# Later weight copies at the start, the output residual on VectorE, layer 0's head projections among its picks, and a last gather in two parts

## The diff under test

Four edits. At the start, the row of norm weights is loaded ahead of the constants, TensorE spreads it over the partitions without waiting for the constants, and ScalarE's four copies of it come after the first two and the last two pairs of roundings. In layer 0's output projection the residual is no longer put into PSUM by an identity matmul: VectorE adds the PSUM bank to `xo`, where ScalarE copied it before, and the projection's first chunks are placed between the last attention steps. In layer 0's expert part each projection of a head from the third on stands before a run of 8 picks and its scores behind that run, and the first four dots come ahead of head 1's `routed`. The last pick of layer 1 is gathered as two transfers of 512 KB, the `u` rows and then the `v` rows, and its weight is multiplied into the spread matrix ahead of the dot; the transposes that kept TensorE busy before it are gone.

```diff
@@ -124,7 +124,7 @@
 RESIDUAL_AT = [PICKS[0] // 2, PICKS[1] // 2]
-WARM = [8, 6]
+WARM = 8

@@ -173,18 +173,19 @@
 FIRST += rests(5, 1, 2) + [("in", KF, 1), ("begin", VF, 0), ("T", KF, 1)] + roundings(5, 3) + [("step", 4)] + rests(5, 3) + [("in", VF, 0), ("step", 5)]
-FIRST += [("begin", VF, 1), ("step", 6), ("in", VF, 1), ("step", 7), ("step", 8), ("begin out", 0), ("step", 9), ("mixT", 0)]
-FIRST += [("begin out", 1), ("step", 10), ("outs", 0, 0, 4), ("mixT", 1), ("outs", 1, 0, 2), ("outs", 0, 4, C), ("outs", 1, 2, C)]
-
-
-PART_ENDS = [[4, PICKS[0]], [2, 8, 12, PICKS[1]]]
+FIRST += [("begin", VF, 1), ("step", 6), ("in", VF, 1), ("step", 7), ("step", 8), ("mixT", 0), ("step", 9)]
+FIRST += [("outs", 0, 0, 2), ("step", 10), ("outs", 0, 2, 4), ("mixT", 1), ("outs", 1, 0, 2), ("outs", 0, 4, C), ("outs", 1, 2, C)]
+
+
+PART_ENDS = [[4, 8] + [8 * n for n in range(2, 2 * PEER_HEADS - 4)] + [PICKS[0]], [2, 8, 12, PICKS[1]]]

...

-DOTS_AHEAD = {(1, 1): 2, (1, 2): 4}
-ROUTING = [[("pq", 0), ("sc", 0), ("pq", 1), ("pq", 2), ("sc", 1), ("pq", 3), ("sc", 2), ("pq", 4), ("sc", 3), ("exp", 0),
-            ("pq", 5), ("sc", 4), ("exp", 1), ("gate", 0), ("pq", 6), ("sc", 5), ("add", 0), ("pq", 7), ("sc", 6), ("sc", 7),
-            ("gate", 1), ("add", 1)],
+DOTS_AHEAD = {(0, 1): 4, (1, 1): 2, (1, 2): 4}
+LATER = [("pq", 2), ("gate", 1), ("add", 1), ("take", 2), ("sc", 2), ("gate", 2), ("add", 2), ("exp", 1)]
+for _h in range(3, PEER_HEADS):
+    LATER += [("pq", _h), ("gate", 2 * _h - 3), ("add", 2 * _h - 3), ("take", _h), ("sc", _h), ("gate", 2 * _h - 2), ("add", 2 * _h - 2)]
+ROUTING = [[("pq", 0), ("take", 0), ("sc", 0), ("pq", 1), ("take", 1), ("sc", 1), ("exp", 0), ("gate", 0), ("add", 0)] + LATER,
            [("pq", 0), ("pt", 0), ("sc", 0), ("pq", 1), ("pq", 2), ("pt", 1), ("exp", 0), ("pt", 2), ("sc", 1), ("gate", 0),
@@ -408,6 +409,7 @@
         idx = part(PEER_HEADS * TOPK, dt=U32)
+        last_row, last_spread = part(1, dt=U32), part(OWN)

@@ -540,8 +543,8 @@
         def _(sp):
+            sp.dma_start(gain_rows, gains[0:DEPTH].rearrange("k d -> (k d)").unsqueeze(0)).then_inc(gain_in, 16)
             sp.dma_start(cf[:], consts).then_inc(consts_in, 16)
-            sp.dma_start(gain_rows, gains[0:DEPTH].rearrange("k d -> (k d)").unsqueeze(0)).then_inc(gain_in, 16)

@@ -622,6 +625,14 @@
                         s = i % SLOTS
+                        if i == sum(PICKS) - 1:
+                            rows = uv[l].rearrange("e (s d) -> (e s) d", s=2)
+                            pool.indirect_dma_start(out=slot(i)[0], out_offset=None, in_=rows,
+                                                    in_offset=bass.IndirectOffsetOnAxis(ap=last_row, axis=0)).then_inc(slot_full[s], 16)
+                            pool.indirect_dma_start(out=slot(i)[1], out_offset=None, in_=rows,
+                                                    in_offset=bass.IndirectOffsetOnAxis(ap=last_row, axis=0), element_offset=D)\
+                                .then_inc(last_v_in, 16)
+                            continue
                         pool.indirect_dma_start(out=slots[:, s * 2 * D:(s + 1) * 2 * D], out_offset=None, in_=uv[l],
@@ -746,15 +757,18 @@

-                for half in range(2):
-                    bank = bank_of("out", l, half)
-                    copy(xo[:, half * COLS:(half + 1) * COLS], bank).then_inc(mm_out, 1)
+                if l == 0:
+                    taken[0] += 2
+                else:
+                    for half in range(2):
+                        bank = bank_of("out", l, half)
+                        copy(xo[:, half * COLS:(half + 1) * COLS], bank).then_inc(mm_out, 1)
                 all_squares(2 * l + 1, [lambda half=half: act.wait_ge(mm_out, J["out", l, half] + 1) for half in range(2)])
...
                 for name, n in ROUTING[l]:
-                    if name == "add":
+                    if name == "add" or (l == 0 and name == "pq"):
                         continue
@@ -766,8 +780,8 @@
                         continue
-                    bank = bank_of(name, l, n)[:, 0:T].rearrange("p (b t) -> p b t", b=2)
-                    if name == "pq":
+                    bank = bank_of("pq" if name == "take" else name, l, n)[:, 0:T].rearrange("p (b t) -> p b t", b=2)
+                    if name == "take":
                         copy(pq_t[:, 2 * n % C:2 * n % C + 2, :], bank).then_inc(mm_out, 1)
@@ -785,22 +799,26 @@
                     i = first_pick(l) + k
+                    last = i == sum(PICKS) - 1
+                    if last:
+                        link(act.activation(last_spread, spread, ACT.Copy, scale=weight[:, k:k + 1]))
                     act.wait_ge(dot_done, i + 1)
                     link(act.activation(gates[:, k:k + 1], dots[:, k:k + 1], ACT.Gelu_apprx_tanh))
-                    ins = act.activation(gates[:, k:k + 1], gates[:, k:k + 1], ACT.Copy, scale=weight[:, k:k + 1])
-                    if i == LAST_PICK:
-                        ins.then_inc(last_gate, 1)
-                        continue
-                    link(ins)
+                    if not last:
+                        ins = act.activation(gates[:, k:k + 1], gates[:, k:k + 1], ACT.Copy, scale=weight[:, k:k + 1])
+                        if i == LAST_PICK:
+                            ins.then_inc(last_gate, 1)
+                            continue
+                        link(ins)
                     if i >= DIAGS:
                         act.wait_ge(pick_used, used_events(i - DIAGS))
-                    act.activation(diag[:, i % DIAGS, 0:width], spread, ACT.Copy, scale=gates[:, k:k + 1]).then_inc(diag_ready, 1)
+                    act.activation(diag[:, i % DIAGS, 0:width], last_spread if last else spread, ACT.Copy, scale=gates[:, k:k + 1]).then_inc(diag_ready, 1)

...
                     own = [k for k in picks_in(l, part) if ks.start <= k < ks.stop]
-                    if own and EARLY_ROUNDS[l] <= r + 1 < ROUNDS[l]:
+                    if own and own[0] == ks.start and EARLY_ROUNDS[l] <= r + 1 < ROUNDS[l]:
                         top_exps(l, r + 1)
@@ -817,15 +835,16 @@

-            for n in range(2 * DEPTH):
+            def spread_gain(n):
                 act.wait_ge(gain_spread, n + 1)
                 copy(gain[:, n // 2, n % 2 * COLS:(n % 2 + 1) * COLS], spread_bank(n)).then_inc(gain_ready, 1)
-                if n == 1:
-                    rows_hi(*H_SPLIT[0])
+
             for q, at in enumerate(H_SPLIT):
-                if q:
-                    rows_hi(*at)
+                rows_hi(*at)
                 split_hi(0, q)
+                if q % 2:
+                    spread_gain(q - 1)
+                    spread_gain(q)
             for item in FIRST:
@@ -1142,6 +1161,9 @@
                                                    in1=place[rows, 1, ks], op0=ALU.mult, op1=ALU.add)
+                if l and h == ROUNDS[1] - 1:
+                    link(ins)
+                    ins = dve.tensor_scalar(last_row, idx[:, PICKS[1] - 1:PICKS[1]], 2.0, None, ALU.mult)
                 ins.then_inc(idx_ready, 1)
@@ -1188,6 +1210,12 @@
                 k = 2 * l + 1
+                if l == 0:
+                    for half in range(2):
+                        j = J["out", 0, half]
+                        dve.wait_ge(mm_done, j + 1)
+                        to = xo[:, half * COLS:(half + 1) * COLS]
+                        dve.tensor_tensor(to, to, ps_mm[:, j % BANKS, :], ALU.add).then_inc(mm_out, 1)
                 for half in range(2):
@@ -1369,20 +1397,17 @@

-            def begin_out(half):
-
-                begun["out", half] = bank_of("out", 0, half)
-                pe.matmul(begun["out", half], ident, xo[:, half * COLS:(half + 1) * COLS], start=True, stop=False)
-
             def out_chunks(half, first, end):
...
                 w = weights("out", 0, half)
+                if first == 0:
+                    begun["out", half] = bank_of("out", 0, half)
                 for c in range(first, end):
...
                         pe.wait_ge(mix_t_ready, 1)
-                    ins = pe.matmul(begun["out", half], mix_t[:, c], w[:, c], start=False, stop=(c == C - 1))
+                    ins = pe.matmul(begun["out", half], mix_t[:, c], w[:, c], start=(c == 0), stop=(c == C - 1))
                 if end == C:
@@ -1562,11 +1587,11 @@
                     if i == LAST_PICK:
-                        warm(WARM[0])
+                        warm(WARM)
                         continue
-                    if l and k == last:
-                        warm(WARM[1])
                     pe.wait_ge(diag_ready, used_events(i))
+                    if i == sum(PICKS) - 1:
+                        pe.wait_ge(last_v_in, 16)
                     if l:
@@ -1580,22 +1605,22 @@

-            pe.wait_ge(consts_in, 16)
             skipped = ("split", "hi", "lo", "squares", "root", "rope", "abs", "lam", "logs", "log", "masks", "bias", "exp table")
             pe.wait_ge(ones_ready, 1)
```

(10 more changed lines are left out.)

## What the kernel has to compute

```python
def peer_ffn(h, w_q, sub_keys, u, v):                     # per block of 128 tokens
    q = (xb @ w_q).reshape(PEER_BLOCK, 8, 2, 128)
    s = jnp.einsum('phcd,hckd->phck', q, keys)            # 128 keys per half
    sv, si = lax.top_k(s, 16)
    cand = sv[:, :, 0, :, None] + sv[:, :, 1, None, :]    # 16 x 16 candidates
    top_s, top_pos = lax.top_k(cand, 16)                  # -> experts (row numbers)
    g = jax.nn.softmax(top_s, axis=-1)
    act = jax.nn.gelu(jnp.einsum('phkd,pd->phk', u[experts], xb))
    return jnp.einsum('phk,phkd->pd', g * act, v[experts])

def reference(x, ...):
    for l in range(2):
        h = rmsnorm(x, norm_mix[l])
        x = x + (mixer_fox_diff if l == 0 else mixer_swa)(h, ...)   # ends in "@ w_out"
        h = rmsnorm(x, norm_ffn[l])
        x = x + peer_ffn(h, peer_w_q[l], peer_sub_keys[l], peer_u[l], peer_v[l])
    return rmsnorm(x, norm_final)
```

## Baseline

| what | value |
|---|---|
| time, median of 3 | 697.23 us (696.71 to 697.6) |
| the profiled execution's own time | 702.65 us |
| span of its slowest core | 700.5 us |
| busy: PE, DVE, ACT, POOL | 476.3, 367.4, 252.2, 172.7 us |
| share of the 16 DMA engines taken by the gathers' queue | 72.4% |
| moved | 217.93 MB, 311 GB/s over the span |
| the chain that ended last | DMA 41%, PE 32%, DVE 12%, issue 8%, ACT 6% |

### Profiler output for the unedited kernel

One profiled execution on the slowest core, in us unless ns is written; L12 is line 12 of the kernel. 1 busy time (PEld: TensorE's weight loads), 2 busy tenths in 40 slices (PEclk: granted clock), 3 DMA queues, 4 the chain that ended last, 5 costly groups with the idle time before them and its releaser, 6 DMA issues.

```text
span 700.5 us, 6154 instructions; the slowest of 8 cores (686.4 to 700.5 us)
## 1 busy us (share of the span) xinstructions
PE 476.3 (68%) x1879; PEld 238.9 (34%) x1879; DVE 367.4 (52%) x951; ACT 252.2 (36%) x706; POOL 172.7 (25%) x172
## 2 busy tenths in 40 slices
PE   7999999898567476486495386386565987423333
PEld 4787656873122132132132132132121643201001
DVE  3778324762654653744743743834333438747443
ACT  4697321134242242242333332432223342524222
POOL 1000000324323223233233142152320003252420
PEclk9999999999979979979989899899999998555555
DMA  8996999979999999999999999999998999999994
GB/s 238 327 315 223 302 310 276 292 222 313 330 310 320 334 320 333 332 326 331 332 327 338 328 309 333 332 330 322 327 335 300 302 335 332 330 335 334 342 322 143
DMA packets 28930, 217.93 MB, mean 311 GB/s; under 512 B 3297, under 2 KB 3809, under 8 KB 5729
## 3 DMA queue, kind: packets, MB, share of 16 engines
q0 software_dynamic: 23040, 167.78, 72.4%
q1 hardware_dynamic: 5762, 49.70, 22.6%
q10 hardware_dynamic: 96, 0.07, 0.0%
HBM read 217.40 MB, written 0.13 MB: 311 GB/s over the span
## 4 chain that ended last, share of the span: by engine, by line
DMA 41%; PE 32%; DVE 12%; issue 8%; ACT 6%; POOL 1%; ACTq 0%; DVEq 0%; POOLq 0%
DMA slots<-uv,route 40%; PE ps_lg L1577 10%; PE ps_mm L1497 4%; PE ps_mm L1385 2%; PE ps_mm L1321 1%; ACT L789 1%; PE ps_mm L1327 1%; PE ps_lg L1572 1%; PE ps_mm L1324 1%; ACT diag L797 1%; PE ps_mm L1508 1%; ACT gates L790 1%; DVE product L1161 1%; DVE route L1134 1%; DVE route L1137 1%
## 5 line engine op out<-in xcount | busy, mean ns | idle before, releaser
L1577 PE MATMUL ps_lg<-slots,diag 128*128 128x512 f32 x508 | 252.6, 637 | 138.9 <-ACT diag L797 137.5
L1161 DVE SCALAR_TENSOR_TENSOR product<-slots,h_rows 128x1024 bf16<-128x1024 f32 x160 | 194.1, 1225 | 241.9 <-DMA slots<-uv,route 241.9
L625 POOL DMA_INDIRECT slots<-uv,route x160 | 168.2, 1051 | 453.8 <-PE ps_lg L1577 270.0
L1577 PEld LDWEIGHTS ps_lg<-slots,diag 128*128 128x128 f32 x508 | 95.0, 200 | 295.2 <-ACT diag L797 206.3
L789 ACT ACTIVATE gates<-dots 128x1 f32<-128x1 f32 x160 | 32.0, 200 | 262.1 <-DVE product L1161 259.6
L1572 PE MATMUL ps_lg<-slots,diag 128*32 128x256 f32 x256 | 32.8, 626 | 61.8 <-ACT diag L797 61.8
L797 ACT ACTIVATE diag<-cf,gates 128x128 f32<-128x128 f32 (+1 forms) x159 | 61.2, 385 | 5.2
L790 ACT ACTIVATE gates<-gates,route 128x1 f32<-128x1 f32 x160 | 47.1, 294 | 5.2
L1572 PEld LDWEIGHTS ps_lg<-slots,diag 128*32 128x32 f32 x256 | 7.1, 141 | 86.6 <-ACT diag L797 86.4
L968 DVE TENSOR_TENSOR w_lo<-ring,w_hi 128x1024 fp32r<-128x1024 f32 x24 | 28.7, 1221 | 7.9 <-ACT w_hi L659 7.8
L659 ACT ACTIVATE w_hi<-ring 128x1024 fp32r<-128x1024 f32 x24 | 24.5, 1052 | 0.7 <-DMA ring<-w 0.7
(11 more groups left out here) (231 smaller groups left out, 516.0 us busy)
## 6 DMA issues: line engine op xcount, KB each, us to landing
ring<-w SPq DMA_DIRECT2D x13, 2048.0 KB, 11.6
ring_behind<-w SPq DMA_DIRECT2D x5, 2048.0 KB, 21.5
ring<-w SPq DMA_DIRECT2D x8, 512.0 KB, 13.4
slots<-uv,route POOLq DMA_INDIRECT x160
keys<-keys_t SPq DMA_DIRECT2D x2, 1024.0 KB, 14.5
slots<-w SPq DMA_DIRECT2D x1, 2048.0 KB, 12.9
h_t<-x_t SPq DMA_DIRECT2D x2, 512.0 KB, 7.8
xo<-x SPq DMA_DIRECT2D x1, 512.0 KB, 12.6
```

What stands on the lines that cost most here:

```text
L625: pool.indirect_dma_start(out=slots[:, s * 2 * D:(s + 1) * 2 * D], out_offset=None, in_=uv[l], in_offset=bass.IndirectOffsetOnAxis(ap=idx[ ...
L1161: dve.scalar_tensor_tensor(out=product[:, k % 2, :], in0=slot(i)[0], scalar=1.0, in1=h_rows[:], op0=ALU.mult, op1=ALU.mult, accum_out=dots ...
L1577: ins = pe.matmul(ps_lg[:, half, :], diag[:, i % DIAGS, :], slot(i)[1][:, half * COLS:(half + 1) * COLS], start=(k == 0), stop=(k == last))
```

## Timing with the edit

The kernel now needs 0.91% less time.

The changed kernel takes 693.24 us, the median of 19 executions (690.61 to 708.86). Set against executions of the kernel before on the same chips, it takes 0.9909 of their time (95% interval 0.9887 to 0.9931). On the 697.23 us of before that is 6.3 us less, with 4.8 to 7.9 as the interval, where 8.5 us were added up and 689 us forecast. The 19 executions of the kernel before that ran beside these have a median of 700.41 us. The profiled execution took 696.82 us.

A forecast was written before the change was run, and what follows sets the result against it. The prediction took DMA transfers to bound both expert parts and TensorE the start. Its terms, 4.2 + 2.0 + 1.0 + 1.3 = 8.5 us, took 697.2 to 688.7; it predicted 689 us, range 685 to 694.

The forecast's parts named there:

- a hole in the transfers of layer 0: Layer 0's expert part, 146 to 152 us, DMA share 0.30: picks added behind two projections, not six, win back 4.2 us.
- the start: Start of the kernel: first weight quarter rounded only at 11.48 us, behind a weight copy; 2 us counted as gained and kept.
- the output projection: Layer 0's output projection: two identity matmuls of about 1.0 us each go, VectorE's add is slightly longer; 1 us gained.
- the last pick: End of layer 1: with u half a transfer earlier, most of the last dot lies under v's transfer; 1.3 us gained.
- only a stretch in which they stand still can be won back: Both expert parts: transfers set the pace, so added TensorE work is free if slots come in time; idle DMA is lost.
- the claim that TensorE bounds this stage: Start of the kernel: the stage is bound by TensorE, so the 2 us won there are kept.
- The other side: Layer 0's heads: ScalarE waits about 3 us for scores, emptying gathers; 12 us lost, about 701 us; chance of slower 0.06.

## Looking back

### Why the prediction was right in its direction and too large in its size

The forecast was 8.5 us in four terms: 4.2 for a hole in the transfers of layer 0, 2.0 for the start, 1.0 for the output projection, 1.3 for the last pick. The kernel takes 0.9909 of its old time, 6.3 us less of 697.23 (4.8 to 7.9). The terms for the projection and for the start failed; the hole and the last pick came as forecast.

**Main cause of the gain: the first slots of layer 0 come free earlier.** In both versions the DMA engines are 0.99 busy in the middle of layer 0, so the step was that only a stretch in which they stand still can be won back. Before, the first adds of picks stood behind seven projections (the prediction counted six) and the first dots behind the routing of head 1; all seven slots were full at 146 to 152 us and the DMA share was 0.30 on the slowest core. Now it is 0.99. With layer 0's lists alone put back, which undoes both the interleaved projections and the dots ahead, the kernel took 696.46 us, a ratio of 0.9982 (0.9943 to 1.002) to before in place of 0.9909 (0.9887 to 0.9931): 5.1 us by the ratios, 3.2 by the medians, against 4.2 forecast.

The hole closed as forecast, but the 4.2 us were the hole of one core. Only cores 4 to 7 have it, in the kernel before and with the lists put back alike, where ScalarE and TensorE pause at 128 to 133 us. With the lists put back these cores lose 2.9 us of transfer time on the mean in it, and their mean span over the executions is 3.5 us longer than in the changed kernel; that of cores 0 to 3, which lose nothing there, is 1.5 us longer. The second difference is hardly clear of its error of 1 us, and between the kernel before and the changed one both halves gain alike, 5.3 and 5.2 us: that the lists are worth time is shown, that the hole is all they are worth is not.

Nor did the projections alone keep the slots. On core 5 of the kernel before the first dot waits for head 1's routing until 141.31, and the first diagonal matrix is done at 146.10, only 0.9 us before TensorE is through with the projections; in the changed kernel the adds start 9.8 us earlier, of which the projections moved alone could give 2.1, by an estimate from the rows, and the dots moved alone nothing.

**The projection: the step that failed.** The forecast took an identity matmul as work that costs 1 us and gives nothing. It also kept TensorE busy. Without it TensorE works 2.9 to 3.3 us of the 5 from 90 to 95 us, where it had 3.7 to 4.3, and then the granted clock falls from 1.00 (the 2.4 GHz level) to 0.50 (1.2 GHz) in the records of 95 to 100 us on four of eight cores, and to 0.71, a mean over both levels, on a fifth. The same matmul records take 3.19 us there and 1.94 where the clock stayed. The first gathers of layer 0 moved from 121.72 to 122.59 us, the mean of eight cores: 123.4 on the five with the fallen clock, 121.2 on the other three. With one useless matmul put back the clock was 1.00 on all eight and the mean 120.87. With the old order of TensorE's work and no such matmul, the clock fell on all eight cores and the mean was 124.01; so it is not the order. With the whole old projection put back, on another chip, the mean was 120.6 against 121.6. So the term was not +1.0 us but a loss of about 1 us in this stage. The Trainium skill, page "TensorE: Matmul & The Clock Gate", section "What's actually happening", says that the throttled level is the default and that activity releases it. The trace agrees: with the matmul in its place the granted clock stayed at 1.00 and the stage was not longer but 1.0 to 1.7 us shorter. With the matmul put back the whole kernel took 693.61 us, no measurable difference from 693.24: the gain is shown for the stage, and not in the total.

**The start: the other step that failed, 0.1 to 0.5 us in place of 2.0.** I read the old first rounding at 11.48 us as waiting only for a copy. The weight itself landed at 10.55 on that core, so only 0.9 us were to be had there, and the first rounding gained 1.1 us on the mean of eight cores (11.51 to 10.44). Then the claim that TensorE bounds this stage missed: near 50 us the roundings wait for a weight load on six of the eight cores, and they start at 49.73 us against 49.87 before. With the old start alone put back they started at 50.26 and the first gathers 0.4 us later, within the 0.7 us between two kernels with the same work up to there; that kernel took 695.35 us, 2.1 us more, which these moments do not explain.

**The last pick: right, 1.3 us forecast.** From layer 1's first gather to the end 112.95 us became 111.43, means of eight cores. With one gather again, on another chip, it was 110.9 against 109.8 with two, and the 2.2 us between the last dot's start and its matmuls were back. Of these only the dot went under the transfer of `v`: the matmuls still start 1.94 us after the last dot's start, but 0.7 us after the last landing in place of 2.2.

**The other side**, ScalarE waiting in each head for the scores, did not come: in the stretch of a head in the middle of the layer, on the slowest core, the DMA share stays at 0.99 with 36.0 us of TensorE work in 51 in place of 32.9.

So the total is 2.2 us short. By the time of the first gathers the start and the projection are 3.9 us short, -0.9 us in place of +3.0. The end gave 0.2 us more than forecast, and the rest of the difference is not accounted for: the size of the main term is known only to between 2.5 and 5.1 us, and the 2.1 us of the start in the total have no moment that shows them.

### What to carry to other kernels

Before taking work out of TensorE, look at the stretch around it: here a useless matmul of 1 us, next to a gap of 1.5 us, kept the clock for the next products, so read the granted clock of every core in that stretch, not only the slowest core's mean. Where transfers are the limit, count only the time in which they stand still, read it on every core before it becomes a term of the sum, and look for the second wait that ends just behind the one you remove. Before counting a gain at the start of a stage, look for the next wait on a load further on: there the gain ends.

### What the runs showed of the hardware that was not expected

The fall of the clock is not the same from core to core: with the same program, and 2.86 to 2.89 us busy of the 5 from 90 to 95 us on each of them, cores 0 and 6 kept 1.00 and cores 1 to 4 fell. Nor does it belong to a core. In the kernel with layer 0's old lists, whose work is the same up to there, cores 0, 4, 5 and 7 fell (0.50 to 0.66) and cores 1, 2, 3 and 6 kept 1.00; their first gathers are at 122.8 and at 121.0 us on the mean. The Trainium skill, the same page and section, calls the clock's ramp variable from run to run. The two runs agree with that for cores 0 and 7, which kept 1.00 in one and fell in the other; why the cores of one execution differ no run here shows.

The clock also falls where the new lists leave TensorE without work. The first adds of layer 0 on core 0, in the changed kernel and in the kernel before:

```profile
133.37 9.21 PE L1602 MATMUL ps_lg<-slots,diag 128*128 128x512 f32 x16 [9.94 <-ACT diag L815]
...
143.32 7.03 PE L1577 MATMUL ps_lg<-slots,diag 128*128 128x512 f32 x16
```

After 9.9 us of idleness the sixteen records take 9.21 us, with the granted clock at 0.50 from 133 to 137 us and 0.94 from 137 to 142; before, at 1.00, they took 7.03. The DMA share is 0.97 and 0.96 in these two windows, against 0.94 from 143 to 150 us before, so in this stretch the slower clock costs the transfers nothing that shows.

In the kernel with layer 0's old lists, ScalarE and TensorE paused for 1.3 to 2.6 us at 129 to 133 us on core 5, with no instruction of another engine as releaser, and TensorE was busy 8.2 to 9.0 of the 10 us from 124 to 134 us on cores 4 to 7 and all 10 on cores 0 to 3; in the kernel before it was 7.7 to 8.8 and 10. What holds them is not known.
